# Compression weights read in four visits of four chunks instead of eight of two, with four row buffers

### What is the reference?

```python
proj = rms_norm(x, norm_w, eps) @ w_in                   # 2048 x 8984, blocks of 512 columns below
blocks = (kv[:, idx] + pos_emb).reshape(b, n_cmp, g, 32 * 128)      # kv: kc with RoPE, or vc
k_cmp, v_cmp = silu(blocks @ w1) @ w2                    # w1: 4096 x 512, one for kc, one for vc
o_a = gate0 * attend(q, k_cmp, v_cmp) + gate1 * selected + gate2 * window
lam = exp(sum(lam_q1 * lam_k1)) - exp(sum(lam_q2 * lam_k2)) + lambda_init
o_b = rms_norm((softmax(q1 k1) - lam * softmax(q2 k2)) @ v, subln_w)   # differential heads
out = rms_norm(x + concat(o_a * silu(z_a), o_b * silu(z_b)) @ w_out, final_norm_w)
```

### What does the change do?

The stream takes four projection chunks and then four compression chunks at a time. Two more row buffers lie over x_nat (free once x is squared) and over the place of the lambda vectors, so these vectors are loaded after the last compression chunk, and what is computed of them moves behind. HEADS_AT and UNIT_AT are not edited: UNIT_AT stays (40, 44, ...), while HEADS_AT follows the last chunk of each block. The last chunk of block 5 moves from position 37 to 39 (HEADS_AT[5] from 40 to 42), those of blocks 3 and 4 from 21 and 29 to 23 and 31; from position 40 on the stream is the same.

```diff
-for _i in range(0, 16, 2):
-    STREAM += _in[9 + max(_i - 1, 0):10 + _i] + _cmp[_i:_i + 2]
+for _i in range(0, 16, 4):
+    STREAM += _in[9 + max(_i - 3, 0):10 + _i] + _cmp[_i:_i + 4]
+STREAM += _in[22:24]
 STREAM += _in[24:]
...
-GATE_AT, GATE_TURN = 9, 13
+GATE_AT, GATE_TURN = 9, 17
...
-HID_TURN, KEYS_AT, VALUES_AT = (K_END + 2, CMP_SCORES_AT), K_END + 6, CMP_SCORES_AT + 1
+HID_TURN, KEYS_AT, VALUES_AT = (K_END + 4, CMP_SCORES_AT), K_END + 12, CMP_SCORES_AT + 1
+LAM_AT = V_END + 2
...
-RAW, SPLIT, ROW_RAW = 4, 3, 2
-LOADS = HALVED[RAW:9] + ROWS[:ROW_RAW]
+RAW, SPLIT, ROW_RAW = 4, 3, 4
+LOADS = HALVED[RAW:9] + ROWS[:2] + HALVED[9:12] + ROWS[2:4]
 for _i in range(0, len(ROWS), ROW_RAW):
-    _n = sum(c < ROWS[_i] for c in HALVED) + RAW + 1
+    _n = sum(c < ROWS[_i] for c in HALVED) + RAW + 2
...
-        row_raw = sb("row_raw", [P, ROW_RAW, CH * NB], at=r1)
+        row_raw = sb("row_raw", [P, 2, CH * NB], at=r1)
+        row_x = sb("row_x", [P, 6 * NB], at=r_x)
...
+        row_3 = sb("row_3", [P, 2 * NB], at=r3 + 4096)
...
+        def row_parts(c):
+
+            n = ROW_PLACE[c] % ROW_RAW
+            if n < 2:
+                return [row_raw[:, n, :]]
+            return [row_x[:, 0:4 * NB]] if n == 2 else [row_x[:, 4 * NB:], row_3[:, :]]
...
+                    if m == 2:
+                        sp.wait_ge(x_squared, TT)
...
-                    act.dma_start(lamv[:, :, :], lam.partition_broadcast(P)).then_inc(lam_in, 16)
...
+                if c == LAM_AT:
+                    act.wait_ge(hid_done, 2)
+                    act.dma_start(lamv[:, :, :], lam.partition_broadcast(P)).then_inc(lam_in, 16)
...
-                if c == 11:
+                if c == LAM_AT + 7:
                     dve.wait_ge(lam_in, 16)
```

More of the change, by code:

```diff
@@ L129, in program @@
         pT_lo = sb("pT_lo", [P, 3, NB], f32r, at=r_x)
-        va_lo = sb("va_lo", [P, TT, NB], f32r, at=r_x + 4 * 3 * NB)
+        va_lo = sb("va_lo", [P, TT, NB], f32r, at=r_x + 12288)
         hT = [sb("hT_hi", [P, KT, SEQ], f32r), sb("hT_lo", [P, KT, SEQ], f32r)]
@@ L276, in values, with row_of @@
             return [m[:, t, at] for m in ((va, va_lo) if b == 2 else (vb, vb_lo))]
+        def row_parts(c):
[3 more added lines that the diff above has]
+            return [row_x[:, 0:4 * NB]] if n == 2 else [row_x[:, 4 * NB:], row_3[:, :]]
+        def row_of(c, i):
+            parts = row_parts(c)
+            n = CH // len(parts)
+            return parts[i // n][:, i % n * NB:(i % n + 1) * NB]
         def block_of(c):
@@ L324, in _ @@
                         wait_used(sp, ROWS[m - ROW_RAW])
-                    sp.dma_start(row_raw[:, m % ROW_RAW, :], stream[c, :, :]).then_inc(row_in[m % ROW_RAW], 16)
+                    if m == 2:
+                        sp.wait_ge(x_squared, TT)
+                    parts = row_parts(c)
+                    w = CH * NB // len(parts)
+                    for i, part in enumerate(parts):
+                        sp.dma_start(part, stream[c, :, i * w:(i + 1) * w]).then_inc(row_in[m % ROW_RAW], 16)
                     continue
@@ L637, in _ @@
                             .then_inc(g_exp, 1)
+                if c == LAM_AT + 8:
                     act.wait_ge(lam_sums, 1)
@@ L971, in _ @@
                     link(dve.reciprocal(gate[:, :, :], gate[:, :, :]))
+                if c == LAM_AT + 11:
                     dve.wait_ge(lam_exp, 1)
@@ L1117, in products_cmp @@
                 m = ROW_PLACE[c]
-                pe.wait_ge(row_in[m % ROW_RAW], 16 * (m // ROW_RAW + 1))
+                pe.wait_ge(row_in[m % ROW_RAW], 16 * len(row_parts(c)) * (m // ROW_RAW + 1))
                 if j == 0:
@@ L1123, in products_cmp @@
                                      blkf[kind][:, CH * j + i, :, :].rearrange("p g n -> p (g n)"),
-                                     row_raw[:, m % ROW_RAW, i * NB:(i + 1) * NB], start=j == 0, stop=j == CMP_BLOCK // CH - 1,
+                                     row_of(c, i), start=j == 0, stop=j == CMP_BLOCK // CH - 1,
                                      tile_position=(0, 32 * i))
```

### What does the profiler show before the change?

How to read it: one execution, slowest core, us unless ns; L and a number is a source line. 1 busy time by engine, 2 the same in 40 slices (tenths; PEclk the granted TensorE clock), 3 DMA queues, 4 the chain that set the end, 5 groups by cost and what they waited for, 6 DMA issues and landing times.

```text
span 493.3 us, 6472 instructions
## 1 busy us (share of the span) xinstructions
PE 482.1 (98%) x2542; PEld 391.1 (79%) x2542; DVE 357.7 (73%) x496; ACT 222.0 (45%) x303; POOL 46.0 (9%) x51
## 2 busy tenths in 40 slices
PE   8999999999999999999999999999999999999993
PEld 7888867777777888888888888888888888888882
DVE  4765969368595897998798848488897998454542
ACT  5658423334333355445345454664535443434331
POOL 1003400020202002020020000002000000203051
PEclk9999999999999999999999999999999999999997
DMA  8999948778789434244253425435784454655005
GB/s 282 409 421 420 355 189 325 316 318 310 306 322 387 153 124 157 86 170 171 86 202 140 149 108 182 170 123 208 277 331 174 167 176 191 242 222 192 1 1 170
DMA packets 18013, 107.71 MB, mean 218 GB/s; under 512 B 2240, under 2 KB 2880, under 8 KB 6080
## 3 DMA queue, kind: packets, MB, share of 16 engines
q1 hardware_dynamic: 16112, 103.95, 55.3%
q10 hardware_dynamic: 1872, 3.36, 1.9%
HBM read 105.20 MB, written 2.10 MB: 218 GB/s over the span
## 4 chain that ended last, share of the span: by engine, by line
PE 96%; DMA 1%; DVE 1%; ACT 1%; issue 0%; POOL 0%; POOLq 0%; DVEq 0%; SPq 0%; ACTq 0%
PE acc L1083 26%; PE acc L1085 26%; PE acc L1084 26%; PE S L1228 3%; PE O L1122 3%; PE acc L1103 1%; PE acc L1106 1%; PE acc L1110 1%; PE S L1245 1%; DMA raw<-stream 1%; PE O L1269 1%; PE O L1263 1%; PE O L1264 1%; PE O L1265 1%; DVE wlo L708 0%; PE O L1148 0%
## 5 line engine op out<-in xcount | busy, mean ns | idle before, releaser
L708 DVE TENSOR_TENSOR wlo<-raw,whi 128x2048 fp32r<-128x2048 f32 x72 | 165.7, 2304 | 83.4 <-ACT whi L434 82.8
L434 ACT ACTIVATE whi<-raw 128x2048 fp32r<-128x2048 f32 x72 | 137.9, 1917 | 163.3 <-PE acc L1085 150.2
L1083 PE MATMUL acc<-whi,hT_hi 128*128 128x512 f32 x440 | 174.3, 396 | 0.0
L1084 PE MATMUL acc<-wlo,hT_hi 128*128 128x512 f32 x440 | 171.4, 390 | 0.0
L1085 PE MATMUL acc<-whi,hT_lo 128*128 128x512 f32 x440 | 171.4, 390 | 0.0
L1083 PEld LDWEIGHTS acc<-whi,hT_hi 128*128 128x128 f32 x440 | 82.6, 188 | 23.4 <-issue 6.7
L1085 PEld LDWEIGHTS acc<-whi,hT_lo 128*128 128x128 f32 x440 | 82.6, 188 | 17.5
L1084 PEld LDWEIGHTS acc<-wlo,hT_hi 128*128 128x128 f32 x440 | 82.7, 188 | 16.6
L381 POOL TENSOR_TENSOR stage<-stage,stage 128x512 f32<-128x512 f32 (+1 forms) x16 | 23.4, 1479 | 183.0 <-DVE stage L759 183.0
L516 ACT ACTIVATE e<-S,small 128x128 f32<-128x128 f32 (+1 forms) x48 | 19.6, 420 | 26.7 <-DVE small L805 26.7
L768 DVE STREAM_TRANSPOSE zT<-stage 32x256 f32<-32x256 f32 x64 | 27.9, 436 | 2.0
(11 more groups left out here) (172 smaller groups left out, 486.3 us busy)
## 6 DMA issues: line engine op xcount, KB each, us to landing
raw<-stream SPq DMA_DIRECT2D x72, 1024.0 KB, 4.9
row_raw<-stream SPq DMA_DIRECT2D x16, 1024.0 KB, 6.4
raw<-stream SPq DMA_DIRECT2D x6, 512.0 KB, 9.6
x_nat<-x_rows SPq DMA_DIRECT2D x2, 1024.0 KB, 15.5
x_nat<-x_rows SPq DMA_DIRECT2D x1, 2048.0 KB, 8.9
xTs<-xT SPq DMA_DIRECT2D x3, 512.0 KB, 12.6
result<-x_nat SPq DMA_DIRECT2D x6, 256.0 KB, 3.2
raw<-stream SPq DMA_DIRECT2D x4, 256.0 KB, 5.9
```

The lines of the kernel that those rows point to most:

```text
L434: act.activation(whi[:, n % SPLIT, :], raw[:, n % RAW, :], ACT.Copy).then_inc(hi_ready, 1)
L708: dve.tensor_tensor(wlo[:, n % SPLIT, :], raw[:, n % RAW, :], whi[:, n % SPLIT, :].bitcast(f32), ALU.subtract)\
L1083: pe.matmul(acc_bank(n), xh, wh, start=k == 0, stop=False)
L1084: pe.matmul(acc_bank(n), xh, wl, start=False, stop=False)
```

### How fast was the old version?

| what | value |
|---|---|
| time, median of 3 runs | 494.6 us (493.87 to 495.35) |
| the profiled execution | 495.11 us |
| its span | 493.3 us |
| PE busy | 482.1 us (98%) |
| DVE busy | 357.7 us (73%) |
| ACT busy | 222.0 us (45%) |
| DMA | 107.71 MB, mean 218 GB/s |
| chain that ended last | PE 96% |

### Did it help?

Change in run time: +1.2%.

The changed kernel takes 500.61 us (median of 5 runs, 499.5 to 500.76) against 494.6 us: the ratio is 1.0116 with a 95% interval of 1.0102 to 1.013, so it is 5 to 6.4 us slower. The span of the profiled execution went from 493.3 to 498.8 us, 5.5 us.

What follows compares the result with a forecast made beforehand. The prediction took TensorE as the bound: 494.6 us less 1.3 for four fewer visits plus 5.6 for the later vbd gives 498.9 us. It stated 498.8 us, range 496.0 to 500.5.

Steps and rivals of the forecast that it cites:

- What bounds the kernel: TensorE, busy for 98% of the span and heading the chain of waits; only what changes its own sequence counts.
- The fewer visits give something back: On TensorE, four visits fewer, each with an estimated fixed cost of 0.3 to 0.35 us, give back about 1.3 us.
- The entering: At the start of a visit on TensorE, a little time lost, counted within the fixed cost of 0.3 to 0.35 us.
- The transfers keep up: Transfers into the four row buffers should keep up, since these can be refilled during four projection chunks.
- vbd comes 5.6 us later: On VectorE, both block 5 turns stand ahead of vbd: 7.4 us more, less part taken by gaps of 1.8 us.
- The sum: Whole kernel: 494.6 - 1.3 + 5.6 = 498.9 us; 498.8 us was predicted.
- The strongest way to the other side: VectorE reaches position 42 with more room, turns hide beside TensorE, only fewer visits remain: 493.3 us; chance of faster 0.09.

### Why the time rose: the prediction step by step

The main cause: the change moved the last chunk of block 5 by two positions of the stream of weight chunks, and with it the two turns of its rotated heads on VectorE (3.7 us each) from positions 40 and 41 to 42 and 43, while the attention unit that needs VectorE next kept its place. There the turns stood ahead of vbd, the spread compressed values that TensorE needs for its first product with the values. With only these turns put back, the changed kernel took 492.6 us, and with only these turns moved, the kernel before took 501.7 us; as changed it takes 500.6 us and it was 494.6 us before.

- **What bounds the kernel** was read rightly: TensorE is busy for 98% of the span and has 96% of the chain, so a wait of it that nothing else hides goes into the time whole. After the first product with the values, the two traces run in parallel to the end: 297.1 us from the next scores on, before (493.3 - 196.24) and after (498.8 - 201.64 = 297.2).
- **The fewer visits give something back.** Right, but sized too low: 1.3 us were forecast, 1.75 us are seen in the trace by position 40, and 492.6 us with the turns put back is 1.7 us under the median measured beside it (494.3 us). Over the stretch from the first visit to position 40 it is 1.70 us, 0.43 us for each of the four visits left out, where 0.3 to 0.35 us had been read from one visit. The trace bears this out: a visit of two chunks with nothing else beside it takes 2.17 us from the last projection matmul ahead of it to the first behind it (104.42 to 106.59); 1.71 us of that are its four rounds (a visit of four chunks is longer by as much: 3.54 us from its start to the next projection matmul against 1.83), and 0.23 us are the usual spacing. That leaves 0.23 us. From the first to the last of the 48 projection matmuls behind a visit it is 10.83 us, where 47 steps of 0.2265 us, their spacing far from a visit, would be 10.65: another 0.18 us, so 0.41 us in all. The entering, which had been guessed, is 0.09 us and lay within the guess; what fell short is the slower spacing behind the visit, of which the estimate had only the first matmul.
- **The transfers keep up.** Right: no wait of TensorE in the changed kernel is for a transfer, and with the turns put back nothing was lost.
- **vbd comes 5.6 us later.** Right in mechanism and size: the work ahead of it grew by two turns, 7.4 us, and gaps of 1.8 us took a part. vbd started at 196.64 instead of 192.79, while TensorE had come to position 40 earlier by 1.75 us: 3.85 + 1.75 = 5.6 us. The forecast saw only one wait in this. In fact TensorE stood still three times: 0.56 us ahead of the turned probabilities (for scores that VectorE masks), 1.79 us for an accumulator that VectorE read late because a turn was ahead (the next projection block needed the bank), and 3.37 us for vbd. They share one delay, so the sum is not larger for it: the three are 5.72 us, less the 0.56 us that it waited for vbd before, and with 0.4 us more, lost mostly where matmuls that used to overlap now end and start at a wait, the way from position 42 to the product is 5.58 us longer.
- **What the forecast left out** is what came after the wait: it had no term for the clock. TensorE's granted clock was 0.50 for 3.2 us behind the 3.37 us of standing still, and the nine matmuls of the product took 3.74 us instead of 2.18. With 13 matmuls put into that wait the clock stayed at 1.00 and the nine took 2.17 us, though the wait for vbd ended no sooner; the time was 499.2 us. The Trainium skill, "TensorE: Matmul & The Clock Gate", section "What's actually happening", says that an idle TensorE is clocked at 1.2 GHz and a busy one at 2.4 GHz. This trace agrees, with granted clocks of 0.50 and 1.00.
- **The sum.** Forecast: 494.6 - 1.3 + 5.6 = 498.9 us, for a stated 498.8 with a range to 500.5. From the trace: -1.75 + 5.58 + 1.56 = 5.4 us, against 5.5 us between the spans and 6.0 us between the medians. The missing term, 1.56 us for the low clock, is larger than the 0.45 us by which the visits were undervalued, and it put the time 0.1 us above the range.
- **The strongest way to the other side** was that VectorE has room at position 42, and 493.3 us. It has none there: its room lies at position 41, 3.8 us in which it waits for the next high part. With the turns at 41 and 42, the first filled that room, the second delayed the product with the values by 1.9 us, and the kernel took 495.2 us against 494.3 us, within 0.3%.

The difference between the medians, 6.0 us, is 0.5 us larger than that between the spans because of the execution that was profiled: before, it took 495.11 us, 0.5 us above its median, while after it took the median itself, 500.61 us. What stays open is why executions of one kernel differ by up to 1.8 us (493.53 to 495.35 us before).

### What carries over to other kernels?

Where programs are laid out by positions of a stream, a change of the stream moves all work whose position is derived from it, and leaves the work with fixed positions: list both before sizing the gain, and look for the pairs that have now closed up. An idle gap on an engine off the critical path is worth something only where it lies; moving 7.4 us of work from a stretch that has gaps of 2.5 and 3.8 us without it into a full one cost over 7 us, four times what the change itself won. And a wait of TensorE is priced with what stands behind it: here 3.4 us of idle time cost 1.6 us more in clock, while waits of 1.5 and 1.8 us cost nothing more in clock.

### What did the runs show of the hardware?

- The granted clock fell to 0.50 behind a wait of 3.37 us (ahead of which TensorE had worked without a gap for 3.0 us), and came back after 3.2 us of matmuls; in between, matmuls of 128x512 started 0.43 us apart instead of 0.23. It did so in the changed kernel and in the kernel before with only the turns moved; there the first matmul behind the wait still ran at the full clock, and the nine took the same 3.74 us. It did not fall behind waits of 0.56, 1.53 and 1.79 us.
- Going from projection matmuls to those in four column groups and back cost about 0.4 us of TensorE's time: 0.43 us as a quarter of the 1.70 us gained by four visits fewer, 0.41 us worked out from the starts around one visit (0.23 us up to the first projection matmul behind it, 0.18 us in the 47 steps after that). TensorE is shown as busy throughout; only the starts of the instructions tell it.
